# A two-layer trunk on eight cores: opening loads reordered, one low part moved ahead of the weight sums, last stores and some weight loads held back, last low parts all on VectorE

## The chip, the cores and the metric

The kernel runs on the 8 cores of one Trainium2 chip. Each core computes 128 of the 1,024 tokens, from a window of up to 1,024 rows that ends with its own; no core waits for another. The time is the device time of the slowest core, in microseconds (us). In the program text `pe` is TensorE (PE), `act` ScalarE (ACT), `dve` VectorE (DVE), `pool` GpSimd (POOL) and `sp` SyncE (SP). SP and POOL request the DMA transfers, each in the order of its own queue.

## The reference

Two layers. Layer 0 mixes tokens by trailing means over 2, 4, 8 and 16 positions with a linear map per group of channels and a scale per channel; layer 1 by retention with four heads. A gated MLP with a causal convolution of width 3 follows in each layer, and there is a root-mean-square norm before and after every part.

```python
def pool_mixer(h, w_groups, scale):
    ...
    y = jnp.einsum('bsgc,gcd->bsgd', diff, w_groups.astype(jnp.float32)).reshape(b, s, d)
    return (y * scale.astype(jnp.float32)).astype(h.dtype)

def conv_glu(h, w_up, conv_w, conv_b, w_down):
    u = h @ w_up
    ...
    gate, val = jnp.split(c, 2, axis=-1)
    return (jax.nn.silu(gate) * val) @ w_down

def reference(x, ...):
    for layer in range(DEPTH):
        h = rms_norm(x, gains[0])
        m = pool_mixer(...) if layer % 2 == 0 else retention(...)
        x = x + rms_norm(m, gains[1])
        h = rms_norm(x, gains[2])
        f = conv_glu(h, w_up[layer], conv_w[layer], conv_b[layer], w_down[layer])
        x = x + rms_norm(f, gains[3])
    return x
```

d is 1024 and the MLP is 2816 wide, in 22 column tiles of 128 for gate and value each.

## The kernel before

**Splits.** Most products of the first layer and of the last one are done in three passes. A matrix is kept as a high part (ScalarE copies it to the narrow form, `split_w` and its like on `act`) and a low part (the matrix less its high part, on VectorE, or on GpSimd for every third slice of the last product, `gpsimd_splits`). `three` (L956 to L958) multiplies high by high, low by high and high by low.

**Opening.** SP requests the eight token tiles `x_p` and their mixing tables in turn; behind the first come the edge rows and small tables, behind the second `cols` and the pooling maps `pw_raw` in two halves. POOL requests the scale row (`pool_scale_b`) once the edge rows are in, and two gain rows once the first half of the maps is in. VectorE multiplies maps by scale row and gains (L1843), ScalarE makes `pw_hi`, POOL `pw_lo` (L744), then TensorE projects tile 0 (`pool_project(0)`). After that a loop over m runs the tiles as a pipeline: mixing of tile m+1, projection of tile m, norms and residual of earlier ones. ScalarE takes the sum of squares of tile 3 (`first_root(3)`) ahead of the root of tile 0's projection (L1434).

**First MLP.** Slices s = 0 to 43 of the up-projection alternate gate and value. The first `CLASSIC` = 2 column tiles are plain products (slices 0 to 3), the other 20 are done with seven half-size products each from sums of weight blocks and sums of tokens: GpSimd combines tokens (`combine_tokens`), VectorE makes the weight sums (`sum_weights`) and the low parts. Between the two kinds VectorE works through one long list in program order: sums for i = 2, their low parts, low parts of slices 2 and 3, taps of the convolution (`classic_taps`), low parts of the combined tokens (L1898), and in the first pass of the loop the taps and gated product of tile 1 ahead of the addition L1973, for which TensorE's fifth product of the pass waits (`GOT_V`).

**Down-projection.** 77 steps, 11 for each of seven products in the order 1, 6, 7, 5, 4, 2, 3. A step needs token blocks that come back through DRAM: `store_gated` on POOL stores each gated tile i, its halves and, by adding DMAs, their sums (`sum_scr`), an even tile with five DMAs, an odd one with five more that end with two adding DMAs between DRAM buffers. Product 1 (steps 0 to 10) reads only the second half of even tiles; product 6 (steps 11 to 21) reads `sum_scr[2]`, which for a block is complete only behind the first of the odd tile's two DMAs between DRAM buffers. A step is 12 matmuls, three for each of four token tiles. SP requests a step's loads (`load_step`) four steps ahead, when `ring_split` frees the slot. From step 5 on, two steps in three also load blocks for a weight difference (`w_difference`, `w_corner`), made by VectorE (L1760), and such a load waits for the difference made two before it.

**Retention.** Weights stream through `w_raw`, `w_own` and `raw_more`. Behind the keys POOL loads the eight token tiles `h_f`, which ScalarE and VectorE or GpSimd split; the gate products j = 0 to 7 run meanwhile, and ScalarE's list alternates high parts of tiles 4 to 7 with the Silu of gates 0 to 3, so that gates 4 and 5 are read behind tile 7. Gate products 6 and 7 wait for them (`gate_slice`). SP requests the weights of gates 8 to 11 (slices 145 to 148) when gates 0 to 3 are done.

**End.** The last product takes 22 slices in four slots, six matmuls each.

## Time and profile before

| | us |
|---|---|
| median of 3 runs | 1142.63 (1141.15 to 1143.8) |
| time of the profiled execution | 1139.32 |
| its span on the slowest core (core 2) | 1137.5 |
| spans of the eight cores | 1128.4 to 1137.5 |
| TensorE busy | 1089.3, 96% |
| VectorE, ScalarE, GpSimd busy | 756.6, 476.6, 333.6 |
| mean granted TensorE clock, by core | 0.982 to 0.986 |

All views are of core 2. TensorE is busy through nearly the whole span, so the time is the sum of its work and of the pauses in it; a pause can also be followed by a stretch at the lower of the two levels of its clock.

### The profile page before, as it was taken

To read this page: it belongs to the slowest core of one execution; us is meant where nothing else is said; L and a number is where in the kernel's file an instruction comes from. 1 tells how busy PE (TensorE), PEld (TensorE's weight loads), DVE (VectorE), ACT (ScalarE), POOL (GpSimd) and SP (SyncE) were. 2 spreads that over 40 slices of the span, in tenths; PEclk is the share of its full clock that TensorE was granted. 3 is DMA by queue.
4 is the path that set the end of the run, shared out by engine and by line. 5 is a ranking of instruction groups with operands and counts; after the bars stand their busy time and mean duration, and the time that the engine had idled before them with its cause. 6 is when DMAs were issued, how large, how long until landed. Compare 5 with 4: busy or idle time off the path is not lost.

```text
span 1137.5 us, 15721 instructions; the slowest of 8 cores (1128.4 to 1137.5 us)
## 1 busy us (share of the span) xinstructions
PE 1089.3 (96%) x6252; PEld 956.7 (84%) x6252; DVE 756.6 (67%) x943; ACT 476.6 (42%) x702; POOL 333.6 (29%) x347
## 2 busy tenths in 40 slices
PE   5997999999999999998999999989997999999997
PEld 5987788888888888886788888888887999999995
DVE  3698788989888888875766869773445101423357
ACT  3863444444444444443543456551115211124365
POOL 1459236455456356211000004010014000301244
PEclk8899999999999999998999999999998999999999
DMA  9731265554554645459858866743329316978881
GB/s 259 225 126 37 84 153 120 148 120 133 141 131 136 155 120 149 107 156 250 241 165 240 249 216 208 217 168 111 130 92 316 115 71 217 346 248 282 296 307 46
DMA packets 71330, 200.02 MB, mean 176 GB/s; under 512 B 8344, under 2 KB 9752, under 8 KB 71256
## 3 DMA queue, kind: packets, MB, share of 16 engines
q1 hardware_dynamic: 51448, 140.50, 39.0%
q0 software_dynamic: 19808, 58.50, 19.1%
q8 instruction: 50, 0.82, 0.3%
q14 instruction: 24, 0.20, 0.1%
HBM read 162.01 MB, written 42.73 MB: 180 GB/s over the span
## 4 chain that ended last, share of the span: by engine, by line
PE 81%; DVE 8%; DMA 6%; ACT 2%; POOL 1%; issue 1%; SPq 1%; DVEq 0%; ACTq 0%
PE ps L956 21%; PE ps L958 21%; PE ps L957 21%; PE ps L1220 15%; DMA w_corner<-in_weights 2%; DMA h_f<-h_scratch 2%; DVE ring_lo L1780 1%; PE ps L1262 1%; PE ps L1015 1%; PE ps L992 1%; DMA x_edge<-in_x 1%; DMA pool_scale_b<-in_pool_scale 1%; DVE a_lo L1806 1%; DVE y_st L1789 1%; DVE y_st L1794 1%
## 5 line engine op out<-in xcount | busy, mean ns | idle before, releaser
L956 PE MATMUL ps<-a_hi,w_hi 128*128 128x512 f32 (+1 forms) x416 | 150.3, 361 | 5.0 <-DVE w_lo L1751 5.0
L957 PE MATMUL ps<-a_lo,w_hi 128*128 128x512 f32 (+1 forms) x416 | 148.9, 358 | 0.0
L958 PE MATMUL ps<-a_hi,w_lo 128*128 128x512 f32 (+1 forms) x416 | 148.7, 358 | 0.0
L956 PE MATMUL ps<-ring_hi 128*128 128x512 f32 x308 | 122.0, 396 | 7.4 <-DVE ring_lo L1778 7.2
L958 PE MATMUL ps<-ring_hi,ring_lo 128*128 128x512 f32 x308 | 120.9, 392 | 0.0
L957 PE MATMUL ps<-ring_lo,ring_hi 128*128 128x512 f32 x308 | 120.9, 392 | 0.0
L1877 DVE SCALAR_TENSOR_TENSOR conv<-u_t,cols,conv 128x1023 f32<-128x1023 f32 x80 | 103.4, 1293 | 19.1 <-ACT conv L1499 17.5
L956 PE MATMUL ps<-t_hi,sum_hi 128*128 128x512 f32 x240 | 93.4, 389 | 0.0
L957 PE MATMUL ps<-t_lo,sum_hi 128*128 128x512 f32 x240 | 93.4, 389 | 0.0
L958 PE MATMUL ps<-t_hi,sum_lo 128*128 128x512 f32 x240 | 93.4, 389 | 0.0
L956 PEld LDWEIGHTS ps<-a_hi,w_hi 128*128 128x128 f32 x416 | 78.9, 190 | 16.8 <-issue 5.2
L958 PEld LDWEIGHTS ps<-a_hi,w_lo 128*128 128x128 f32 x416 | 79.0, 190 | 11.5
L957 PEld LDWEIGHTS ps<-a_lo,w_hi 128*128 128x128 f32 x416 | 79.0, 190 | 11.2
L1515 ACT ACTIVATE sum_hi<-sum_f 128x1024 fp32r<-128x1024 f32 x20 | 21.2, 1062 | 135.2 <-DVE sum_f L1922 135.2
L956 PEld LDWEIGHTS ps<-ring_hi 128*128 128x128 f32 x308 | 58.5, 190 | 21.9 <-DVE ring_lo L1778 9.3
L1430 ACT ACTIVATE ring_hi<-w_raw 128x1024 fp32r<-128x1024 f32 x44 | 46.5, 1060 | 58.4 <-PE ps L958 26.1
L1751 DVE TENSOR_TENSOR w_lo<-w_raw,w_hi 128x1024 fp32r<-128x1024 f32 x32 | 43.3, 1353 | 41.2 <-ACT w_hi L1409 41.2
L958 PEld LDWEIGHTS ps<-ring_hi,ring_lo 128*128 128x128 f32 x308 | 58.4, 190 | 12.3
L957 PEld LDWEIGHTS ps<-ring_lo,ring_hi 128*128 128x128 f32 x308 | 58.5, 190 | 12.0
L1780 DVE TENSOR_TENSOR ring_lo<-w_raw,ring_hi 128x1024 fp32r<-128x1024 f32 x44 | 59.9, 1369 | 13.0 <-ACT ring_hi L1430 12.9
L2224 DVE SCALAR_TENSOR_TENSOR conv_g<-ps,cols,conv_g 128x128 f32<-128x128 f32 x84 | 29.5, 351 | 41.9 <-ACT conv_g L1719 40.4
L1499 ACT ACTIVATE conv<-u_t,cols 128x1024 f32<-128x1024 f32 x40 | 49.8, 1246 | 16.1 <-DVE u_t L1982 11.1
(299 smaller groups left out, 2584.3 us busy)
## 6 DMA issues: line engine op xcount, KB each, us to landing
w_raw<-in_weights SPq DMA_DIRECT2D x94, 512.0 KB, 5.0
raw_more<-in_weights SPq DMA_DIRECT2D x48, 512.0 KB, 7.0
sum_scratch<-conv POOLq DMA_DIRECT2D x66, 256.0 KB, 4.8
w_own<-in_weights SPq DMA_DIRECT2D x32, 512.0 KB, 5.5
w_raw<-sum_scratch SPq DMA_DIRECT2D x44, 256.0 KB, 3.2
w_raw<-in_weights SPq DMA_DIRECT2D x44, 256.0 KB, 4.4
w_raw<-g_scratch SPq DMA_DIRECT2D x33, 256.0 KB, 3.9
g_scratch<-conv POOLq DMA_DIRECT2D x11, 512.0 KB, 5.9
```

The costliest lines, as they stand in the source:

```text
L956: mm(dst, lhs[0], rhs[0], start=start, stop=False, skip_group_check=more)
L957: mm(dst, lhs[0], rhs[1], start=False, stop=False, skip_group_check=more)
L958: return mm(dst, lhs[1], rhs[0], start=False, stop=stop, skip_group_check=more)
L992: last = pe.transpose(pair(bank)[:, k * P:(k + 1) * P], src[:, k * P:(k + 1) * P], ident)
L1220: ins = mm(dst, raw_of(s)[:, k * P:(k + 1) * P], rhs(k), start=first and k == 0, stop=last and k == KT - 1)
L1430: run(hi[:, :], raw, ACT.Copy).then_inc(ring_hi_done, 1)
L1499: run(conv[i % 2][:, z, :], src, ACT.Identity, scale=taps[:, 0, 2, tile:tile + 1], bias=taps[:, 0, 3, tile:tile + 1]).then_inc(tap_done, 1)
L1515: run(sum_hi[:, SUM2:SUM3 + 1, :], sum_f[:, SUM2:SUM3 + 1, :], ACT.Copy).then_inc(sub_hi_done, 1)
L1751: tt(lo, raw_of(s), f32(hi), ALU.subtract).then_inc(split_dve, 1)
L1780: tt(lo[:, :], raw, f32(hi[:, :]), ALU.subtract).then_inc(ring_split, 1)
L1877: ins = stt(out=dst[:, z, back:], in0=src[:, 0:SEQ - back], scalar=taps[:, 0, 2 - back, tile:tile + 1], in1=dst[:, z, back:], op0=ALU.mult ...
L2224: ins = stt(out=mine, in0=up_of(n)[:, HALO - back:OWN - back], scalar=taps[:, 1, 2 - back, tile:tile + 1], in1=mine, op0=ALU.mult, op1=ALU ...
```

## The change

Five parts. (1) POOL requests the scale row first of all, and SP requests `cols` and the maps right behind tile 0, ahead of the edge rows and tile 1. On VectorE, ScalarE and TensorE the scaling, high parts and projection of tile 0 move ahead of the edges and the mixing of tile 1; the two gain rows now wait for the edge rows. (2) `sum_weights` is cut in two, and slice 2's high part on ScalarE and low part on VectorE go between the first sum and the rest; slice 3's go ahead of the taps, slice 6's behind those of `w22`. (3) For the last even gated tile (i = 20) POOL holds all stores but the first until down-projection step 10 has ended (`LATE_STORES` = 11), and with them all stores of tile 21 behind in its queue; SP waits for that first store alone where it loads product 1's last block. (4) SP requests the weights of gates 8 to 11 only when all eight `h_f` tiles have landed. (5) `gpsimd_splits` is always false.

```diff
+LATE_STORES = 11
...
 def gpsimd_splits(s):
-    return s >= DOWN1 and (s - DOWN1) % 3 == 2
+    return False
...
+                if s == GATE0 + 2 * RAW_BASE:
+                    for t in range(TT):
+                        sp.wait_ge(x_in[t], 32)
                 sp.dma_start(raw_of(s), weights[stored_slice(s)]).then_inc(raw_full[slot], 16)
...
-                    sp.wait_ge(g_stored[0], EVEN_STORES * k + 64)
+                    sp.wait_ge(g_stored[0], EVEN_STORES * k + (64 if k < KD - 1 else 16))
...
+            pool.dma_start(pool_scale_b[:, :], row(pool_scale)).then_inc(scale_in, 16)
             pool.wait_ge(edge_in, 16)
-            pool.dma_start(pool_scale_b[:, :], row(pool_scale)).then_inc(scale_in, 16)
-            pool.wait_ge(pw_in[0], 16)
...
                     pool.dma_start(g_scr[i][:, half1], src[:, half1]).then_inc(g_stored[0], 16)
+                    if i == FT - 2:
+                        pool.wait_ge(slice_done, DOWN0 + LATE_STORES)
                     pool.dma_start(sum_scr[3][j], src[:, half0]).then_inc(g_stored[0], 16)
...
             keep_busy(SECOND_IDLE, 5)
+            pool_project(0)
             pe.wait_ge(small_in, 16)
             mix_edges()
             pool_mix(1)
-            pool_project(0)
...
-                if i + 1 < FT:
+                if CLASSIC < i < FT - 1:
                     split_w(2 * i + 2)
...
             subtract_weights(CLASSIC)
+            sum_halves(CLASSIC)
+            split_w(2)
             sum_weights(CLASSIC)
             low_sums(CLASSIC)
             low_sum1(CLASSIC)
-            split_w(2)
+            split_w(3)
             classic_taps(0, 0)
-            split_w(3)
```

VectorE ahead of the first slice that needs a new low part, before; `sum_f` are weight sums, `w_lo` the low part of slice 2:

```order
L1914 TENSOR_TENSOR sum_f<-w_raw 128x512 [waits tr_done,raw_full1,raw_full0]
L1920 TENSOR_TENSOR sum_f<-w_raw 128x512
L1922 TENSOR_TENSOR sum_f<-sum_f,w_raw 128x512 [waits dve_chain]
L1924 TENSOR_TENSOR sum_f<-w_raw,sum_f 128x512 [waits w_summed]
L1904 TENSOR_TENSOR sum_lo<-sum_f,sum_hi 128x1024 [waits w_summed,sub_hi_done]
L1928 TENSOR_TENSOR sum_lo<-sum_f,sum_hi 128x512 [waits sub_hi_done]
L1751 TENSOR_TENSOR w_lo<-w_raw,w_hi 128x1024 [waits w_hi_done]
L1877 SCALAR_TENSOR_TENSOR conv_74<-ps,cols,conv_74 128x1023 [waits tap_done]
```

The same place with the change:

```order
L1918 TENSOR_TENSOR sum_f<-w_raw 128x512 [waits tr_done,raw_full1,raw_full0]
L1924 TENSOR_TENSOR sum_f<-w_raw 128x512
L1756 TENSOR_TENSOR w_lo<-w_raw,w_hi 128x1024 [waits w_hi_done]
L1930 TENSOR_TENSOR sum_f<-sum_f,w_raw 128x512 [waits dve_chain]
L1932 TENSOR_TENSOR sum_f<-w_raw,sum_f 128x512 [waits w_summed]
L1908 TENSOR_TENSOR sum_lo<-sum_f,sum_hi 128x1024 [waits w_summed,sub_hi_done]
L1936 TENSOR_TENSOR sum_lo<-sum_f,sum_hi 128x512 [waits sub_hi_done]
L1756 TENSOR_TENSOR w_lo<-w_raw,w_hi 128x1024 [waits w_hi_done]
L1881 SCALAR_TENSOR_TENSOR conv_74<-ps,cols,conv_74 128x1023 [waits tap_done]
```

The low part of slice 2 moved up past four operations, and the one of slice 3 (last `w_lo` of the second piece) past two taps.

POOL at the stores of gated tiles 20 (`conv_74`) and 21 (`conv_75`), before:

```order
L784 DMA g_scratch<-conv_74 128x512 [waits mult_done]
L785 DMA sum_scratch<-conv_74 128x512
L786 DMA sum_scratch<-conv_74 128x512
L787 DMA sum_scratch<-conv_74 128x512
L789 DMA sum_scratch<-conv_74 128x512 [waits g_stored0]
L791 DMA sum_scratch<-conv_75 128x512 [waits mult_done]
L792 DMA g_scratch<-conv_75 128x1024
L793 DMA sum_scratch<-conv_75 128x512
L795 DMA sum_scratch<-sum_scratch 128x512 [waits g_stored1]
L798 DMA sum_scratch<-sum_scratch 128x512 [waits sums_stored]
```

With the change:

```order
L786 DMA g_scratch<-conv_74 128x512 [waits mult_done]
L789 DMA sum_scratch<-conv_74 128x512 [waits slice_done]
L790 DMA sum_scratch<-conv_74 128x512
L791 DMA sum_scratch<-conv_74 128x512
L793 DMA sum_scratch<-conv_74 128x512 [waits g_stored0]
L795 DMA sum_scratch<-conv_75 128x512 [waits mult_done]
L796 DMA g_scratch<-conv_75 128x1024
L797 DMA sum_scratch<-conv_75 128x512
L799 DMA sum_scratch<-sum_scratch 128x512 [waits g_stored1]
L802 DMA sum_scratch<-sum_scratch 128x512 [waits sums_stored]
```

No store moved in the queue; the second one of tile 20 has got a wait, and eight DMAs stand behind it.

SP's first requests, before:

```order
L660 DMA x_p<-in_x 128x1024
L661 DMA mix_m_111<-in_pool_tables 128x512
L664 DMA x_edge<-in_x 128x1x1024
L665 DMA edge_m<-in_edge_tables 128x448
L666 DMA small<-in_small_tables 128x131
L660 DMA x_p<-in_x 128x1024
L661 DMA mix_m_111<-in_pool_tables 128x512
L668 DMA cols<-in_columns 128x392
L672 DMA pw_raw<-in_pool_w 128x4x256 x2
L660 DMA x_p<-in_x 128x1024
L661 DMA mix_m_111<-in_pool_tables 128x512
```

With the change:

```order
L665 DMA x_p<-in_x 128x1024
L666 DMA mix_m_111<-in_pool_tables 128x512
L668 DMA cols<-in_columns 128x392
L671 DMA pw_raw<-in_pool_w 128x4x256 x2
L673 DMA x_edge<-in_x 128x1x1024
L674 DMA edge_m<-in_edge_tables 128x448
L675 DMA small<-in_small_tables 128x131
L665 DMA x_p<-in_x 128x1024
L666 DMA mix_m_111<-in_pool_tables 128x512
L665 DMA x_p<-in_x 128x1024
L666 DMA mix_m_111<-in_pool_tables 128x512
```

`cols` and both halves of the maps moved ahead of the edge rows, small tables and tile 1.

## Rows read from the trace of the kernel before

**Rows 1.** Who waited for whom, TensorE, whole span: us in total, times, longest.

```profile
PE ps L1220 <- ACT gates L1658: 7.6, 2, 6.9
...
PE ps L956 <- DVE ring_lo L1778: 7.2, 5, 3.7
...
PE ps L956 <- POOL pw_lo L744: 6.0, 2, 5.3
...
PE ps L956 <- DVE w_lo L1751: 5.0, 1, 5.0
...
PE ps L956 <- POOL w_lo_down L896: 1.0, 1, 1.0
```

**Rows 2.** Timeline of the opening, all engines: start us, us, what [idle before].

```profile
12.21 0.70 POOL L728 DMA_DIRECT2D pool_scale_b<-in_pool_scale  x1 [11.78 <-DMA x_edge<-in_x]
...
22.34 1.67 DVE L1843 SCALAR_TENSOR_TENSOR pw_raw<-pw_raw,cols,pool_scale_b 128x256 f32<-128x256 f32 x4 [5.64 <-DMA pool_scale_b<-in_pool_scale]
...
27.70 2.51 POOL L744 TENSOR_TENSOR pw_lo<-pw_raw,pw_hi 128x512 fp32r<-128x512 f32 x2 [1.03 <-ACT pw_hi L1476]
...
28.98 0.33 SPq L660 DMA_DIRECT2D x_p<-in_x  x1
...
31.99 1.02 ACT L1434 ACTIVATE junk<-ps 128x1024 bf16<-128x1024 f32 x1 [0.84 <-PE ps L958]
```

**Rows 3.** Busy time by window, first 13 us; last columns clock, DMA share, GB/s.

```profile
0.00:13.00 13.00, 7.35 (x48) 6.96 (x48) 2.05 (x5) 5.02 (x8) 0.89 (x5) 1.00 0.81 208
```

**Rows 4.** Timeline from the weight sums to the first pass of the loop.

```profile
95.04 1.78 DVE L1920 TENSOR_TENSOR sum_f<-w_raw 128x512 f32<-128x512 f32 x1
...
100.04 1.05 ACT L1409 ACTIVATE w_hi<-w_raw 128x1024 fp32r<-128x1024 f32 x1
...
104.06 2.28 DVE L1751 TENSOR_TENSOR w_lo<-w_raw,w_hi 128x1024 fp32r<-128x1024 f32 x1
...
120.53 2.60 DVE L1877 SCALAR_TENSOR_TENSOR conv<-ps,cols,conv 128x1023 f32<-128x1023 f32 x2 [4.64 <-ACT conv L1499]
...
140.94 0.68 DVE L1973 TENSOR_TENSOR u_t<-ps,base_t 128x512 f32<-128x512 f32 x1
```

**Rows 5.** Timeline, POOL and VectorE around the first steps of the down-projection.

```profile
493.03 0.81 POOL L798 DMA_DIRECT2D sum_scratch<-sum_scratch  x1 [3.71 <-DMA sum_scratch<-sum_scratch]
...
512.29 0.69 DVE L1932 TENSOR_TENSOR u_t<-ps,base_t 128x512 f32<-128x512 f32 x1
...
539.40 0.82 POOL L798 DMA_DIRECT2D sum_scratch<-sum_scratch  x1 [8.04 <-DMA sum_scratch<-sum_scratch]
...
588.76 0.55 POOL L863 DMA_DIRECT2D x_st<-x_scratch  x1 [4.57 <-PE ps L958]
...
599.63 0.53 POOL L863 DMA_DIRECT2D x_st<-x_scratch  x1 [4.91 <-PE ps L958]
```

**Rows 6.** DMA issues of the page, the loads of token sums: count, KB, us to landing.

```profile
w_raw<-sum_scratch SPq DMA_DIRECT2D x44, 256.0 KB, 3.2
```

**Rows 7.** Timeline around the gate products, TensorE and ScalarE.

```profile
865.60 3.85 PE L1220 MATMUL ps<-own,w_own 128*128 128x130 f32 x32 [0.67 <-ACT gates L1658]
...
871.06 1.06 ACT L1663 ACTIVATE h_hi<-h_f 128x1024 fp32r<-128x1024 f32 x1 [1.28 <-DMA h_f<-h_scratch]
...
875.08 1.06 ACT L1663 ACTIVATE h_hi<-h_f 128x1024 fp32r<-128x1024 f32 x1 [2.37 <-DMA h_f<-h_scratch]
...
876.36 6.25 PE L1220 MATMUL ps<-own,w_own 128*128 128x130 f32 x32 [6.92 <-ACT gates L1658]
```

**Rows 8.** Busy time by window, behind the pause of the gate products.

```profile
874.00:882.00 8.00, 5.64 (x28) 5.64 (x29) 8.00 (x6) 2.88 (x7) 2.77 (x1) 0.57 0.76 284
```

**Rows 9.** Timeline of the last product, TensorE and GpSimd.

```profile
1115.10 0.47 PE L956 MATMUL ps<-w_hi_down,g_hi 128*128 128x512 f32 x1
...
1119.60 0.47 PE L956 MATMUL ps<-w_hi_down,g_hi 128*128 128x512 f32 x1
...
1120.71 3.23 POOL L896 TENSOR_TENSOR w_lo_down<-raw_more,w_hi_down 128x1024 fp32r<-128x1024 f32 x1 [1.26 <-ACT w_hi_down L1409]
```

More of the change, by code:

```diff
@@ L654, in load @@
                     return
+                if s == GATE0 + 2 * RAW_BASE:
+                    for t in range(TT):
+                        sp.wait_ge(x_in[t], 32)
                 sp.dma_start(raw_of(s), weights[stored_slice(s)]).then_inc(raw_full[slot], 16)
+            maps = pool_w.rearrange("g (c p) n -> p (g c) n", p=P)
             for t in range(TT):
@@ L662, in _ @@
                 if t == 0:
+                    sp.dma_start(cols[:, :], columns).then_inc(cols_in, 16)
+                    for n in range(2):
+                        part = slice(KT // 2 * n, KT // 2 * (n + 1))
+                        sp.dma_start(pw_raw[:, part, :], maps[:, part, :]).then_inc(pw_in[n], 16)
                     last_rows = x.rearrange("(t s) c -> t s c", s=P)[:, P - WMAX:, :]
@@ L666, in _ @@
                     sp.dma_start(small[:, :], small_tables).then_inc(small_in, 16)
-                if t == 1:
-                    sp.dma_start(cols[:, :], columns).then_inc(cols_in, 16)
-                    maps = pool_w.rearrange("g (c p) n -> p (g c) n", p=P)
-                    for n in range(2):
-                        part = slice(KT // 2 * n, KT // 2 * (n + 1))
-                        sp.dma_start(pw_raw[:, part, :], maps[:, part, :]).then_inc(pw_in[n], 16)
             first_half, second_half = slice(0, HALF), slice(HALF, d)
@@ L1466, in _ @@
             pool_high(0)
+            for g in range(G):
+                ks = slice(g * GC, (g + 1) * GC)
+                act.wait_ge(pw_scaled, g + 1)
+                run(pw_hi[:, ks, :], pw_raw[:, ks, :], ACT.Copy).then_inc(pw_hi_done, 1)
             act.wait_ge(edge_in, 16)
@@ L1472, in _ @@
             pool_high(1)
-            for g in range(G):
-                ks = slice(g * GC, (g + 1) * GC)
-                act.wait_ge(pw_scaled, g + 1)
-                run(pw_hi[:, ks, :], pw_raw[:, ks, :], ACT.Copy).then_inc(pw_hi_done, 1)
             first_root(2)
@@ L1560, in _ @@
                 if i == CLASSIC:
+                    split_w(2 * i + 2)
                     silu(1)
@@ L1828, in _ @@
             scale_table(0)
-            pool_low(0)
-            dve.wait_ge(edge_root, 1)
-            chain.mark(dve.reciprocal(stat[:, 2, 6:7], stat[:, 1, 7:8]))
-            chain.wait()
-            dve.wait_ge(edge_table_in, 16)
-            dve.tensor_scalar(edge_mix[:, :], edge_m[:, :], stat[:, 2, 6:7], None, ALU.mult).then_inc(edge_scaled, 1)
-            scale_table(1)
             dve.wait_ge(cols_in, 16)
@@ L1846, in _ @@
                 if g == 1:
-                    pool_low(1)
+                    pool_low(0)
+            dve.wait_ge(edge_root, 1)
+            chain.mark(dve.reciprocal(stat[:, 2, 6:7], stat[:, 1, 7:8]))
+            chain.wait()
+            dve.wait_ge(edge_table_in, 16)
+            dve.tensor_scalar(edge_mix[:, :], edge_m[:, :], stat[:, 2, 6:7], None, ALU.mult).then_inc(edge_scaled, 1)
+            scale_table(1)
+            pool_low(1)
             scale_table(2)
@@ L1914, in subtract_weights, with sum_halves, sum_weights @@
                 tt(sum_f[:, SUM3, :], gate[:, 0:HALF], val[:, 0:HALF], ALU.subtract)
-            def sum_weights(i):
-                gate, val = raw_of(2 * i), raw_of(2 * i + 1)
+            def sum_halves(i):
+                val = raw_of(2 * i + 1)
                 wait_product(dve, i - 1, MADE5)
                 chain.mark(tt(sum_f[:, SUM1, :], val[:, 0:HALF], val[:, HALF:d], ALU.add))
+            def sum_weights(i):
+                gate = raw_of(2 * i)
                 chain.wait()
@@ L1934, in _ @@
             subtract_weights(CLASSIC)
+            sum_halves(CLASSIC)
+            split_w(2)
             sum_weights(CLASSIC)
@@ L1937, in _ @@
             low_sum1(CLASSIC)
-            split_w(2)
+            split_w(3)
             classic_taps(0, 0)
-            split_w(3)
             classic_taps(0, 1)
@@ L1956, in _ @@
                     older_taps(i - 1, 0, u_t[:, 0, :], 2 * i)
-                if i + 1 < FT:
+                if CLASSIC < i < FT - 1:
                     split_w(2 * i + 2)
@@ L1968, in _ @@
                 else:
+                    split_w(2 * i + 2)
                     classic_taps(1, 1)
@@ L1979, in _ @@
                 if i + 1 < FT:
+                    sum_halves(i + 1)
                     sum_weights(i + 1)
```

## Prediction

> **What bounds the kernel now.** I read the granted clocks and spans of the cores first, then who waited for whom on TensorE, then the timeline around each long wait. TensorE is busy for 1089.3 of 1137.5 us, so the time is its work plus its pauses, and a change is worth the pauses it takes away and what a pause drags behind it. The waits fall into places that the five parts touch [rows 1]: the pooling maps' low part in the opening (6.0 us), the low part of slice 2 (5.0), the low parts of the down-projection's steps (7.2), the Silu of the gate products (7.6), a low part by GpSimd in the last product (1.0). The other cores show the same waits within a few us, so I take core 2 as the measure.
>
> What a pause drags behind it can be seen at the gate products [rows 7]: 32 records of products took 3.85 us ahead of the pause of 6.92 us and 6.25 behind it, and the mean granted clock from 874 to 882 us is 0.57 [rows 8], that is mostly the lower level, 1.2 GHz of 2.4. The pause cost 6.9 + 2.4 us.
>
> **Part 1, the opening.** Scaling the maps starts at 22.34, behind 5.64 us of waiting for the scale row, which POOL had requested only at 12.21, when the edge rows were in [rows 2]. With the change it waits for tile 0, its table, `cols`, scale row and maps: 0.52 + 0.26 + 0.20 + 0.52 + 1.05 = 2.55 MB. The core moved 208 GB/s over its first 13 us [rows 3], 2.7 MB; so the maps are in at about 12.5, ten us earlier. That does not pass on whole. POOL makes the low parts behind its wait for the edge rows; those are now requested behind the maps and land at (2.55 + 0.52) MB, near 15. Four low parts at 1.25 each [rows 2] end near 21, the projection near 22, against 31.99 less its 0.84 of waiting: 31.15. Now the edges and the mixing of tile 1, which were done ahead of it, follow. And ScalarE reads tile 3 before the root of tile 0: tile 3 landed at 28.98, where SP requests the next but one [rows 2]; a read like that of 1.02 us and its root, 1.5 in all, put it at 30.5, 1.5 us earlier than now. Tile 3 itself may land 1 or 2 us sooner, as the gain rows no longer compete with it. Bounds: 0 (tile 3 later by the bytes put ahead of tile 1) and 4. I take **2.5**.
>
> **Part 2, the seam.** VectorE's first sums end at 96.8; then come 7.3 us of sums and low parts up to 104.06, and 2.28 us for the low part of slice 2, for which TensorE waits 5.0 us, from 101.4 to 106.4 [rows 1, 4]. Moved up, that low part waits only for ScalarE's high part, which needs slice 0 done: no later than 100.04, where ScalarE starts it behind other work without a pause, and as TensorE works until 101.4 and slice 1's last 24 products, half as wide as a step's, take 24 x 2.72 / 24 = 2.7 us, near 98.7. So it ends between 101 and 103, and TensorE's wait shrinks to 0.4 or so. But VectorE has the same list of work left, and the fifth product of the loop's first pass waits for its operation at 140.94. What counts is VectorE's idle time up to there: before, 4.64 us for a tap of slice 2 [rows 4], which goes when TensorE is 5 us earlier; with the change, some 2.9 (96.8 to 99.7) ahead of the high part. The net is 4.64 - 2.9 = 1.7 us; the other 3 us of TensorE's lead turn into a pause at the fifth product. Bounds: -0.5 if that pause drags the lower clock behind it as in rows 8, and 4 if VectorE runs quicker where GpSimd's combining no longer meets it. I take **1.7**.
>
> **Part 3, the stores.** A step of the down-projection takes (599.63 - 588.76) / 4 = 2.72 us, and step 24 starts at 588.76. From 512.29 on, 24 steps would take 65.2 us; they took 76.5. So 11.2 us are lost [rows 5]: 7.2 in waits for low parts [rows 1], the rest in slow products behind them. VectorE waits there for `w_corner` blocks, and they land late because they share the DMA engines with POOL's stores: an adding DMA between DRAM buffers took 8.04 us to land here against 3.71 one tile pair earlier [rows 5]. With nine of the ten stores held, the blocks should be in time and nearly all 11.2 us go.
>
> The price comes at step 21, the first to read the last pair's sum. Step 10 ends at 512.3 + 29.9 = 542.2; step 21 could start 27.2 us later. In between lie: eight requests at about 0.65 us, 5.3; three landings one behind another (three stores; three stores; an adding DMA), each 3.71 to 8.04, so 11.1 to 24.1; the load of the sum, 3.2 [rows 6]; and five half-size copies and subtractions at 0.6, 3.0. That is 22.6 to 35.6 us: no wait at best, 8.4 at worst. As SP stands still while it waits for the sum, the last landing should be a quick one: 5.3 + 7 + 7 + 3.7 + 6.2 = 29.2, a wait of 2.0. I add 1.5 for slow products behind it and 1 for loads of the second product that the stores now meet. Gain **6.7**; bounds 0 (11.2 less 8.4 and 2.8 of lower clock and contention) and 11.2.
>
> Here a rule speaks against the change. In the rows, stores and loads slow each other by a factor of 2 (8.04 against 3.71). The Trainium skill, DMA: Bandwidth & Descriptors, section on queues, rings and completion order, says that each DMA engine goes round between the queue rows that have work, a packet at a time, so that POOL's stores take up to half of every engine wherever they stand. By that rule they only take their half from the second product's loads instead of the first one's; this is rival 1.
>
> **Part 4, gate weights.** The Silu of gates 4 and 5 is read behind tiles 6 and 7, for which ScalarE waited 1.28 and 2.37 us [rows 7], as eight weight slices share the engines with them. Without slices 145 to 152 in flight those waits go: 3.6 us, and the pause shrinks from 6.92 to about 3. Whether the clock still falls is open; I take more than half of the 2.4 us: **5.2**. Bounds: 2.5 (tiles still late behind slices 141 to 144) and 6.5. The held weights are needed at gate 8, behind two mixing products of 24 matmuls each, some 9 us after the landing of tile 7, if they were late, each us would count.
>
> **Part 5, last low parts.** GpSimd's low part took 3.23 us [rows 9], and TensorE's third steps came every 4.50 us where 18 products at 2.72 / 12 make 4.1: 0.3 to 0.4 lost four times, and the wait of 1.0 [rows 1]. VectorE does the low part in between 1.2 (twice the 0.68 of a half-size one) and 2.28 [rows 4]; alone, it should stay near 1.2, under the 1.36 us of a step. Gain **2.0**, bounds 0 (VectorE just too slow) and 2.8.
>
> **Sum.** 2.5 + 1.7 + 6.7 + 5.2 + 2.0 = 18.1. The profiled execution took 1139.3, so 1121.2; the median of the runs is 3.3 above it: **1124.5 us**.
>
> **Rivals.**
> 1. The held stores only change place: landings near 8 us, step 21 waits 8 us and part 3 gives nothing. For it: 8.04 us is what such a landing takes beside loads [rows 5], and the second product has loads too. Against it: a step of that product loads 256 KB less. 1124.5 + 6.7 = **1131**.
> 2. Opening and seam pass nothing on, as tile 3 and VectorE's list set them: 1124.5 + 4.2 = **1129**.
> 3. No change in all (within 2.3 us of 1142.6): every stage gives its pause back one stage on. Nothing after the gates shows idle that could take 5 us, so I hold it unlikely.
> 4. Slower: the held chain decides. It would cost more than all else brings (11.4 + 11.2 us) if step 21 waited over 22 us, with landings of 12 us and more each; at 15 us each, the chain is 5.3 + 45 + 6.2 = 56.5 us, the wait 29, part 3 loses 20 instead of gaining 6.7, and the time is **1151**. No landing in the rows is above 8.04 [rows 5].
>
> **How the numbers follow.** Forecast (parts as summed, 1118 to 1128): 0.52. All better than taken (part 3 whole, the clock kept): 0.08, 1116 to 1118. Rival 1: 0.22. Rival 2: 0.10. Rival 3: 0.04. Rival 4: 0.04. The range 1116 to 1134 leaves out the last two and the tails of the others. 0.2% (2.3 us) is about what a measurement can tell from no change: faster 0.92, same 0.04, slower 0.04.
>
> **What would show it.** Map scaling starts near 12 us and the first root of a projection near 29.5; TensorE's wait for slice 2's low part is under 1 us and a new one of 2 to 4 us stands ahead of the fifth product at about 135; no waits in steps 5 to 10, and one at step 21; step 24 starts some 7 us sooner after step 0; the gates' pause is about 3 us; no GpSimd in the last product and 4.1 us per three steps. A step 21 wait over 6 us, or a gate pause still over 5, would make the number wrong.

## The result: 1135.06 us, 1.1 us above the range

| | before | changed |
|---|---|---|
| median, us (4 runs each) | 1142.13 (1141.15 to 1143.8) | 1135.06 (1130.64 to 1135.64) |
| ratio to before | 1 | 0.9923, 95% interval 0.9906 to 0.994 |
| profiled execution, us | 1139.32 | 1135.14 |
| span of the slowest core | 1137.5 (core 2) | 1133.3 (core 5) |
| mean span of the eight cores | 1133.3 | 1125.8 |

The change is faster, as forecast, but by 7.1 us between the medians (8.8 by the ratio) where 18.1 were forecast. In some executions one half of the cores is granted a lower clock and takes longer; the runs of this table agree within 0.5% per kernel and are not of that kind, and below such executions are left out where they would fall on the half that is compared. The waits of TensorE on the slowest core of the changed kernel, to be held beside [rows 1] (us in total, times, longest):

```profile
PE ps L960 <- POOL pw_lo L746: 10.8, 1, 10.8
PE ps L960 <- DVE ring_lo L1783: 9.9, 5, 5.2
PE ps L960 <- issue: 4.0, 1, 4.0
PE ps L1019 <- DVE mix L1826: 4.0, 2, 3.2
...
PE ps L1224 <- ACT gates L1663: 3.1, 1, 3.1
...
PE ps L960 <- DVE w_lo L1756: 0.3, 1, 0.3
```

The gates' wait (7.6 before) and that for slice 2's low part (5.0) have gone down as forecast, and GpSimd's 1.0 of the last product is gone. But the wait for the pooling maps' low part is 10.8 instead of 6.0, and the one for the ring's low part 9.9 instead of 7.2. The wait for the ring's low part is one core's: core 2 has 6.5 us in it and the other six 3.3 to 4.6, against 5.7 to 7.2 on the cores of the kernel before.

One core is therefore no measure. I took the same points of the program on all eight cores and averaged them:

| mean of 8 cores, us | before | changed |
|---|---|---|
| first root of a projection (L1434, now L1438) | 30.98 | 34.93 |
| first weight sums (L1914, now L1918) | 91.57 | 96.76 |
| from there to step 0 of the down-projection | 419.3 | 417.9 |
| step 0 (VectorE's L1932, now L1940) to step 28 (GpSimd's fourth load of `x_st`) | 86.35 | 84.13 |
| from there to the first mixing product behind the gates | 281.1 | 275.3 |
| from there to the last product | 215.6 | 215.2 |
| last product to the end | 39.4 | 36.5 |

So the opening is a loss of 5.2 us where a gain of 2.5 was forecast, and the stores bring 2.2 here instead of 6.7. The other parts come out near the forecast. Before and changed are one execution each here.

**The opening.** Timeline of the changed kernel on core 5 (start us, us, what, idle before), beside [rows 2]:

```profile
10.80 1.68 DVE L1839 SCALAR_TENSOR_TENSOR pw_raw<-pw_raw,cols,pool_scale_b 128x256 f32<-128x256 f32 x4 [3.95 <-DMA pw_raw<-in_pool_w]
11.71 0.63 ACT L1474 ACTIVATE pw_hi<-pw_raw 128x512 fp32r<-128x512 f32 x1 [1.70 <-DVE pw_raw L1839]
18.30 0.54 POOL L732 DMA_DIRECT2D gain_post<-in_norm_gain  x1 [16.33 <-DMA x_edge<-in_x]
19.47 4.96 POOL L746 TENSOR_TENSOR pw_lo<-pw_raw,pw_hi 128x512 fp32r<-128x512 f32 x4
20.88 0.55 PE L960 MATMUL ps<-pw_hi,a_hi 128*128 128x256 f32 x1 [10.81 <-POOL pw_lo L746]
26.14 2.17 PE L1007 MATMUL ps<-edge_mix,x_edge 128*128 128x112 f32 x16
28.15 1.96 PE L1019 MATMUL ps<-mix,x_p 128*128 128x128 f32 x16
30.55 1.02 ACT L1461 ACTIVATE a_hi<-ps 128x1024 fp32r<-128x1024 f32 x1 [1.28 <-PE ps L1025]
31.47 1.05 ACT L1455 ACTIVATE junk<-x_p 128x1024 bf16<-128x1024 f32 x1
32.84 1.04 ACT L1455 ACTIVATE junk<-x_p 128x1024 bf16<-128x1024 f32 x1
34.20 1.00 ACT L1438 ACTIVATE junk<-ps 128x1024 bf16<-128x1024 f32 x1
```

The maps are scaled at 10.8 us here and at 12.0 in the mean of the cores, where 12.5 was forecast. Then GpSimd stands behind its wait for the edge rows until 18.3. The projection of tile 0 runs from 20.9 to 26.1, and only then come the edges, the mixing of tile 1 and its high part (30.55, on core 2 before at 20.10). ScalarE's reads of tiles 2 and 3 stand behind that high part, and the root of tile 0 behind them. Tile 3 had landed at 27.7, before that high part had even begun, so it set nothing.

**The seam**, beside [rows 4]: VectorE's low part of slice 2 ends at 103.65 and TensorE waits 0.26 us for it. The operation at the fifth product is at 139.95, 44.5 us behind the first sums instead of 47.6, and TensorE's pause of 4.02 us stands right ahead of it ("issue" means that the profile names no releaser).

```profile
101.79 1.86 DVE L1756 TENSOR_TENSOR w_lo<-w_raw,w_hi 128x1024 fp32r<-128x1024 f32 x1 [2.87 <-ACT w_hi L1413]
103.80 0.47 PE L960 MATMUL ps<-a_hi,w_hi 128*128 128x512 f32 x1 [0.26 <-DVE w_lo L1756]
139.95 0.68 DVE L1983 TENSOR_TENSOR u_t<-ps,base_t 128x512 f32<-128x512 f32 x1
140.74 0.76 PE L960 MATMUL ps<-t_hi,w_hi 128*128 128x512 f32 x1 [4.02 <-issue]
```

**The stores**, beside [rows 5], on core 5:

```profile
547.03 0.56 POOL L789 DMA_DIRECT2D sum_scratch<-conv  x1 [43.53 <-issue]
554.73 0.90 POOL L793 DMA_DIRECT2D sum_scratch<-conv  x1 [6.07 <-DMA sum_scratch<-conv]
555.85 1.23 POOL L796 DMA_DIRECT2D g_scratch<-conv  x1
568.17 0.87 POOL L799 DMA_DIRECT2D sum_scratch<-sum_scratch  x1 [10.54 <-DMA sum_scratch<-conv]
568.28 0.69 DVE L1765 TENSOR_TENSOR w_difference<-w_difference,w_corner 128x512 f32<-128x512 f32 x1 [6.29 <-DMA w_corner<-in_weights]
570.83 0.79 PE L960 MATMUL ps<-ring_hi 128*128 128x512 f32 x1 [5.15 <-DVE ring_lo L1783]
573.36 0.81 POOL L802 DMA_DIRECT2D sum_scratch<-sum_scratch  x1 [4.32 <-DMA sum_scratch<-sum_scratch]
```

The three stores of the odd tile take 10.5 us to land, and a `w_corner` block that was requested at 558.2 lands behind them, at 568.3. TensorE waits 5.15 us for what is made of it, at about step 18. On this core the load of the last sum does not hold TensorE: SP waits 9.8 us for that sum (until 573.1), and the load is still in time for step 21. On core 2 it is not. There SP waits 11.6 us, and ScalarE and TensorE stand for what is loaded then:

```profile
577.44 0.63 ACT L1426 ACTIVATE ring_hi<-w_raw 128x512 fp32r<-128x512 f32 x1 [6.08 <-DMA w_raw<-sum_scratch]
579.97 0.79 PE L960 MATMUL ps<-ring_hi 128*128 128x512 f32 x1 [2.28 <-DVE ring_lo L1783]
```

Cores 1, 3 and 7 have the same wait with 1.45, 1.23 and 1.31 us, the other four none. That is 0.8 us in the mean of the cores.

**The gates**, beside [rows 7, 8]: the pause is 3.08 us, the 32 records behind it take 5.50 us (6.25 before), and the mean granted clock from 874 to 882 us is 0.79 instead of 0.57.

```profile
875.78 5.50 PE L1224 MATMUL ps<-own,w_own 128*128 128x130 f32 x32 [3.08 <-ACT gates L1663]
...
874.00:882.00 8.00, 6.22 (x40) 6.22 (x41) 7.95 (x5) 4.00 (x12) 3.45 (x2) 0.79 0.75 244
```

In the last product GpSimd no longer works, and TensorE takes 4.17 us for three steps with their 18 products (4.50 in [rows 9]).

### The profile page after: what moved, and what is told of

It reads as the page before. It is cut to its first block, busy times and chain, and to the rows that moved or that the text cites. A ratio compares the mean times of both kernels' runs of the same rounds, so it can differ in the third digit from the quotient of the medians.

```text
span 1133.3 us, 15725 instructions; the slowest of 8 cores (1120.3 to 1133.3 us)
## 1 busy us (share of the span) xinstructions
PE 1086.8 (96%) x6252; PEld 956.3 (84%) x6252; DVE 763.1 (67%) x950; ACT 476.2 (42%) x702; POOL 313.8 (28%) x340
## 4 chain that ended last, share of the span: by engine, by line
PE 83%; DVE 7%; DMA 6%; ACT 2%; issue 1%; SPq 1%; POOL 0%; DVEq 0%; POOLq 0%; ACTq 0%
PE ps L960 21%; PE ps L962 21%; PE ps L961 21%; PE ps L1224 15%; DMA w_corner<-in_weights 3%; DMA x_edge<-in_x 1%; DVE ring_lo L1785 1%; PE ps L1019 1%; DMA h_f<-h_scratch 1%; PE ps L1266 1%; PE ps L996 1%; DVE y_st L1794 1%; DVE y_st L1799 1%; DVE a_lo L1811 1%; DVE w_lo L1756 1%
## 5 line engine op out<-in xcount | busy, mean ns | idle before, releaser
L1434 ACT ACTIVATE ring_hi<-w_raw 128x1024 fp32r<-128x1024 f32 x44 | 46.6, 1060 | 57.8 <-PE ps L962 37.5
L1413 ACT ACTIVATE w_hi<-w_raw 128x1024 fp32r<-128x1024 f32 x32 | 33.7, 1053 | 61.2 <-DMA w_raw<-in_weights 33.6
```

The lines of the kernel that those rows point to most:

```text
L1413: run(split_of(s)[0], raw_of(s), ACT.Copy).then_inc(w_hi_done, 1)
L1434: run(hi[:, :], raw, ACT.Copy).then_inc(ring_hi_done, 1)
```

## Experiments

The four chips that these ran on (A to D) granted a lower clock than the first, mostly to cores 4 to 7, so the median of the slowest core tells little there. I compare the mean span of cores 0 to 3 with that of the kernel before on the same chip and in the same rounds. Each kernel has 5 to 12 executions in it, the kernel before 7 to 32; the standard error of a difference stands in brackets. The points of the program are read from each run's trace as above. The changed kernel itself ran on chips A and D. What is held against it on B and C takes for granted that it would have measured the same there.

**Undone one at a time.** Chip A had again, no_open, no_stores and gain_behind.

> The changed kernel once more, as the measure for the three kernels beside it. Every theory expects the 1135.06 us and the ratio 0.992 to the kernel before that the first runs gave, within 0.3%; a ratio of 0.990 or 0.994 would still be the same kernel.

> The changed kernel with its opening (requests and the order on TensorE, VectorE and ScalarE) put back as before. Theory (the new opening loses time: the first weight sums came at 96.76 us in the mean of the cores against 91.57 before, as the edges and the mixing of tile 1 stand behind the projection of tile 0): the 5.2 us come back, so about 1130 us, ratio 0.988, and the first root of tile 0's projection is back from 34.9 to 31.0 us. Rival (the stages behind make up for a late opening, as VectorE's list sets the seam): 1134 to 1136, ratio 0.992 to 0.994.

The requests on SP and GpSimd, and the order on VectorE, ScalarE and TensorE, are put back. Here is TensorE's part:

```
             pool_mix(0)
             keep_busy(SECOND_IDLE, 5)
-            pool_project(0)
             pe.wait_ge(small_in, 16)
             mix_edges()
             pool_mix(1)
+            pool_project(0)
```

> The changed kernel with the stores of the last pair no longer held back. Theory (the held stores mostly change place: step 0 to step 28 became 2.2 us shorter in the mean of the cores, and one core waits 5.2 us for the low part ahead of step 21 behind a w_corner block of 5.4 us): about 2 us slower than the changed kernel, 1137, ratio 0.9945. Rival 1 (the forecast: the hold brings 6.7 us): 1142, ratio 0.999. Rival 2 (the slowest core loses by the hold, so that the program gains nothing by it): 1133 to 1135, ratio 0.992 or below.

```
-                    if i == FT - 2:
-                        pool.wait_ge(slice_done, DOWN0 + LATE_STORES)
...
-                    sp.wait_ge(g_stored[0], EVEN_STORES * k + (64 if k < KD - 1 else 16))
+                    sp.wait_ge(g_stored[0], EVEN_STORES * k + 64)
```

> The changed kernel with GpSimd's requests for the two gain rows, and with them its wait for the edge rows, moved behind its four low parts of the maps. Theory (that wait, which ended at 18.3 us while the first high part was made by about 12.3, is what made the opening late): the low parts end near 17.5 instead of 24.4, the projection of tile 0 ends near 20 instead of 26.1, the first root of its projection is at 30 instead of 34.2, and the time is 4 us less than that of the changed kernel, 1131, ratio 0.989. Rival A (the tiles' landings set the opening: tile 1 at 20.6, tile 3 at 27.7 us): the root comes at 32 to 34 and the time is 1133 to 1135. Rival B (the half clock of the first projection decides, its work runs from 20.9 to 26.1 at a granted clock of 0.50, and it would be as slow earlier): low parts early, but the projection still takes 5 us, root at 31, time 1132.

```
-            pool.wait_ge(edge_in, 16)
-            pool.dma_start(gain_post[:, :], row(norm_gain[0, 1])).then_inc(gain_in, 16)
-            pool.dma_start(gain_pre[:, :], row(norm_gain[0, 2])).then_inc(gain_in, 16)
             for g in range(G):
                 ...
                 tt(pw_lo[:, ks, :], pw_raw[:, ks, :], f32(pw_hi[:, ks, :]), ALU.subtract).then_inc(pw_split, 1)
+            pool.wait_ge(edge_in, 16)
+            pool.dma_start(gain_post[:, :], row(norm_gain[0, 1])).then_inc(gain_in, 16)
+            pool.dma_start(gain_pre[:, :], row(norm_gain[0, 2])).then_inc(gain_in, 16)
```

Measured, as differences of the mean span from the kernel before (1151.5 us): again -9.6 (0.7), no_open -13.5 (0.6), no_stores -4.3 (0.7), gain_behind -13.3 (1.0) us. So the opening costs the changed kernel 3.9 us, the held stores bring 5.3, and moving GpSimd's wait gives 3.7 of the opening's loss back. The first weight sums stand at 96.5 us in again, at 92.0 in no_open and at 92.0 in gain_behind. The theory of no_open holds in direction (5.2 expected), and that of gain_behind in its time, but its root comes at 31.7 in the mean and not at 30. Of the stores I had expected 2 and got 5.3: the 87.8 us from step 0 to step 28 without the hold (six cores) against 83.5 with it say nearly as much (4.3). Why the same stretch had become only 2.2 shorter on the first chip is open.

In gain_behind (core 0) the low parts begin at 12.15, not at 19.47. They end at 18.4 and the projection of tile 0 at 19.9, about when the edge rows are read (17.52):

```profile
12.15 2.71 POOL L742 TENSOR_TENSOR pw_lo<-pw_raw,pw_hi 128x512 fp32r<-128x512 f32 x2 [10.20 <-ACT pw_hi L1474]
17.21 0.58 PE L960 MATMUL ps<-pw_hi,a_hi 128*128 128x256 f32 x1 [1.07 <-POOL pw_lo L742]
17.52 1.06 ACT L1455 ACTIVATE junk<-x_edge 128x1024 bf16<-128x1024 f32 x1 [0.92 <-DMA x_edge<-in_x]
19.94 3.08 PE L1007 MATMUL ps<-edge_mix,x_edge 128*128 128x112 f32 x16
25.25 1.02 ACT L1461 ACTIVATE a_hi<-ps 128x1024 fp32r<-128x1024 f32 x1 [1.28 <-PE ps L1025]
29.08 1.00 ACT L1438 ACTIVATE junk<-ps 128x1024 bf16<-128x1024 f32 x1
```

The root is at 29.1 here, where the forecast had it (29.5). But on four of the eight cores it is at 33.6 to 34.4, as the edge rows land up to 4 us later there (on core 1 they are read at 21.88). There the edge rows set the opening.

**The other three parts, and two variants.** On chip B:

> The changed kernel with the opening of before in all but one thing: GpSimd requests the scale row at once, not behind the edge rows, and its wait for the maps stands ahead of the gain rows. Theory (in the changed opening it was not the order of requests but what stood behind GpSimd's wait that cost; before, scaling started at 22.3 us after a wait of 5.6 us for this row, so it can start near 17, but the first root of tile 0's projection is held by tile 3's landing at 29 us and the reads behind it): the root at 29.5 to 31 us, the first weight sums 0 to 1.5 us ahead of the 91.96 us that they have with the opening of before, 4.5 to 6 us ahead of the changed kernel, and the time 4 to 5 us below that of the changed kernel, near 1130.5 on a chip like the first, ratio 0.988. Rival (the wait of 5.6 us was passed on whole): the root at 26 to 27 us, the time 8 us below that of the changed kernel, 1127, ratio 0.985.

GpSimd's requests, against those of the kernel before:

```
+            pool.dma_start(pool_scale_b[:, :], row(pool_scale)).then_inc(scale_in, 16)
             pool.wait_ge(edge_in, 16)
-            pool.dma_start(pool_scale_b[:, :], row(pool_scale)).then_inc(scale_in, 16)
             pool.wait_ge(pw_in[0], 16)
```

> The changed kernel without the wait for the eight token tiles ahead of the last eight gate weight slices. Theory (the forecast, and step 28 to the first mixing product behind the gates became 5.7 us shorter in the mean of the cores): 5.5 us slower than the changed kernel, ratio 0.997 where the changed kernel has 0.992. Rival (only the 3.6 us for which ScalarE waited for tiles come and go, the lower clock stays): ratio 0.995.

```
-                if s == GATE0 + 2 * RAW_BASE:
-                    for t in range(TT):
-                        sp.wait_ge(x_in[t], 32)
```

> The changed kernel with the low parts of slices 2 to 4 and the sums of the first weights in the order of before. Theory (the new pause of 4 us ahead of the fifth product gives back most of what slice 2's low part frees; first weight sums to step 0 became 1.4 us shorter in the mean of the cores): 1.5 us slower than the changed kernel, ratio 0.9935. Rival A (the part is worth the 3.4 us that stand at the fifth product's operation): ratio 0.995. Rival B (it is worth nothing): ratio 0.992.

On ScalarE and VectorE slices 2 to 4 are split where they were before, here on VectorE:

```
             subtract_weights(CLASSIC)
-            sum_halves(CLASSIC)
-            split_w(2)
             sum_weights(CLASSIC)
             low_sums(CLASSIC)
             low_sum1(CLASSIC)
-            split_w(3)
+            split_w(2)
             classic_taps(0, 0)
+            split_w(3)
```

> The changed kernel with the last pair's stores held for 5 steps of the down-projection instead of 11 (the one store that the first product reads counts on a semaphore of its own). Theory 1 (the stores cost what they meet: the first product loads a column block more a step than the second): stores in steps 5 to 16 cost 1 to 3 us more than in steps 11 to 21, so step 0 to step 28 takes about 85.5 us against 83.5 held for 11 steps and 87.8 unheld, and the ratio is 0.994 where the changed kernel has 0.992. Theory 2 (they hurt only where VectorE and ScalarE have no work in reserve, in the first steps after step 0, and the chain of landings then ends well ahead of step 21, which takes the wait of up to 9.8 us of the load queue away): 82 us, ratio 0.9905. Theory 3 (forecast's rival: they only change place): 83.5 us, ratio 0.992.

```
-LATE_STORES = 11
+LATE_STORES = 5
...
-                    sp.wait_ge(g_stored[0], EVEN_STORES * k + (64 if k < KD - 1 else 16))
+                    if k < KD - 1:
+                        sp.wait_ge(g_stored[0], EVEN_STORES * k + 64)
+                    else:
+                        sp.wait_ge(g_first, 16)
```

Against the kernel before (1162.4 us): scale_first -11.5 (0.4), no_gates -5.4 (0.5), no_seam -7.4 (0.7), late5 -6.2 (0.5) us. The ratios with their intervals are 0.9928 (0.9894 to 0.9963), 0.9948 (0.9917 to 0.998), 0.9917 (0.9882 to 0.9952) and 0.995 (0.9913 to 0.9987). Against the changed kernel's -9.6 (the same on chip A and chip D) the gates' hold is worth 4.2 us (5.5 expected) and the seam 2.2 (1.5 expected). The intervals of these ratios all take in the changed kernel's 0.9923, so the two values rest on the mean spans of different chips, with about 1 us of error each. Holding the stores for 5 steps instead of 11 loses 3.4 of their 5.3 us, a little more than the 1 to 3 that my first theory gave them. Step 0 to step 28 takes 87.2 us there, as long as without the hold; that rules out the second theory and the third.

late5 shows why. The wait of no_stores has only moved. First core 2 of no_stores, then core 2 of late5:

```profile
530.61 0.87 POOL L796 DMA_DIRECT2D sum_scratch<-sum_scratch  x1 [8.08 <-DMA sum_scratch<-conv]
535.43 0.69 DVE L1762 TENSOR_TENSOR w_difference<-w_difference,w_corner 128x512 f32<-128x512 f32 x1 [7.05 <-DMA w_corner<-in_weights]
537.38 0.80 PE L957 MATMUL ps<-ring_hi 128*128 128x512 f32 x1 [4.42 <-DVE ring_lo L1780]
```

```profile
551.62 0.87 POOL L803 DMA_DIRECT2D sum_scratch<-sum_scratch  x1 [10.77 <-DMA sum_scratch<-conv]
553.47 0.69 DVE L1769 TENSOR_TENSOR w_difference<-w_difference,w_corner 128x512 f32<-128x512 f32 x1 [6.34 <-DMA w_corner<-in_weights]
556.03 0.79 PE L964 MATMUL ps<-ring_hi 128*128 128x512 f32 x1 [4.87 <-DVE ring_lo L1787]
```

On this core, each time three stores are in flight together, one `w_corner` block keeps VectorE waiting 6 to 7 us and TensorE stands 4 to 5 us. Over cores 0 to 5 the longest such wait of a core is 2.2 to 4.4 us in no_stores and 2.1 to 4.9 in late5. Such blocks are loaded at eleven of the steps 5 to 20. With 11 steps held the burst meets only the last few of them: core 5 of the first chip pays, cores 0 and 1 hardly (at most 1.8 us).

The held stores pay because they then meet fewer blocks for which something waits. The Trainium skill, DMA: Bandwidth & Descriptors, section on queues, rings and completion order, says that a DMA engine goes round between the queues that have work, so that stores take their share of it wherever they stand. The traces of no_stores and late5 agree, with 4.42 and 4.87 us at two places.

In scale_first I was wrong. The root is at 32.6 us in the mean, 1.2 later than in no_open (31.4), which has the opening of before, and the first weight sums are 1.6 later and not 0 to 1.5 earlier. In the mean of the cores VectorE starts to scale the maps at 19.3 instead of 21.1. But the edge rows are read at 14.6 instead of 12.3, beside the load of the scale row, and with them tile 1 comes later. The second half of the maps stands behind the low part of tile 1 in VectorE's list, and starts at 25.2 instead of 23.8. So the wait of 5.64 us for the scale row was not what held the opening.

**The last product, the edges, and fewer stores at once.** On chip C:

> The changed kernel with every third low part of the last product back on GpSimd. Theory (the forecast's mechanism: GpSimd's low part of 3.2 us held the third steps; from the first matmul of the last product to the end it took 39.4 us before and 36.5 in the changed kernel, in the mean of the cores): 2.9 us slower than the changed kernel; ratio 0.9945 where the changed kernel has 0.992. Rival (the end of the kernel hides it, only the wait of 1.0 us counts): 1 us slower, ratio 0.993.

```
-    return False
+    return s >= DOWN1 and (s - DOWN1) % 3 == 2
```

> The kernel with the gain rows' requests behind GpSimd's low parts, and in addition the edge rows and their tables requested ahead of the maps instead of behind them. In gain_behind the maps' low parts were done by 18.4 to 21.1 us, but the edge rows landed at 17.5 us on one half of the cores and at 21.9 on the other, and what follows them set the first root at 29 us on the one half and at 34 on the other. Theory (the edges and tile 1 behind the first projection are the second cause): the root comes at 28 to 30 us on all cores, the first weight sums at 90 us against 91.9, the time 1.5 to 2 us below that of gain_behind, near 1129 on the first chip, ratio 0.987. Rival (the landings just change places, and the maps land 2 us later): the root at 31 to 32 us, sums at 92, ratio 0.988 to 0.989.

```
+                    sp.dma_start(x_edge[:, :], last_rows).then_inc(edge_in, 16)
+                    sp.dma_start(edge_m[:, :], edge_tables).then_inc(edge_table_in, 16)
+                    sp.dma_start(small[:, :], small_tables).then_inc(small_in, 16)
                     for n in range(2):
...
-                    sp.dma_start(x_edge[:, :], last_rows).then_inc(edge_in, 16)
-                    sp.dma_start(edge_m[:, :], edge_tables).then_inc(edge_table_in, 16)
-                    sp.dma_start(small[:, :], small_tables).then_inc(small_in, 16)
```

> The changed kernel with the held stores in two parts: behind 11 steps only the four that the sum for step 21 is made of, behind 21 steps the other six. Unheld, the stores cost TensorE one wait of 3.6 to 4.4 us in steps 6 to 10; held for 5 steps one of 3.7 to 4.9 in steps 14 to 17; held for 11, one of 0.3 to 5.2 at steps 17 to 21. Theory (the wait is for the corner blocks of the weights' differences, which are loaded up to step 20, and the ten stores between them are what makes them late): fewer stores beside them and the rest behind the last of them take most of it away; step 0 to step 28 takes 80 to 81.5 us against 83.5 for the changed kernel, ratio 0.990. Rival A (the chain of landings for step 21 is what counts, not the blocks): it becomes shorter by one landing too, but the blocks stay late: 82.5 to 83.5, ratio 0.9915. Rival B (the stores at steps 21 to 28 make the loads of the third product late): 84 or more, ratio 0.993.

The new function for the last pair, with REST_STORES = 21; its first four stores count on a semaphore of their own, and the waits elsewhere are fitted to that:

```
+                pool.wait_ge(slice_done, DOWN0 + LATE_STORES)
+                pool.dma_start(sum_scr[1][j], even[:, half0]).then_inc(g_last, 16)
+                pool.dma_start(sum_scr[2][j], even[:, half1]).then_inc(g_last, 16)
+                pool.wait_ge(g_last, 48)
+                pool.dma_start(sum_scr[1][j], odd[:, half0], accum_op=ALU.add).then_inc(g_last, 16)
+                pool.wait_ge(g_last, 64)
+                pool.dma_start(sum_scr[2][j], sum_scr[1][j], accum_op=ALU.add,
+                               max_dma_last_dim=4 * HALF).then_inc(sums_stored, 16)
+                pool.wait_ge(slice_done, DOWN0 + REST_STORES)
+                pool.dma_start(sum_scr[3][j], even[:, half0]).then_inc(g_stored[0], 16)
...
```

Against the kernel before (1145.1 us): no_splits -7.7 (0.5), edge_ahead -8.7 (0.5), split_stores -12.5 (0.4) us. Held against -9.6 again, VectorE's low parts are worth 1.9 us (2.9 expected), and splitting the held stores brings 2.9 more than the changed kernel has. Step 0 to step 28 takes 80.9 us there, and from 540 us on VectorE waits at most 2.30 us for a block on its core 0:

```profile
548.61 0.90 POOL L793 DMA_DIRECT2D sum_scratch<-conv  x1 [5.50 <-DMA sum_scratch<-conv]
553.05 0.69 DVE L1794 TENSOR_TENSOR w_difference<-w_difference,w_corner 128x512 f32<-128x512 f32 x1 [2.30 <-DMA w_corner<-in_weights]
554.52 0.84 POOL L795 DMA_DIRECT2D sum_scratch<-sum_scratch  x1 [5.01 <-DMA sum_scratch<-conv]
```

edge_ahead went against my theory: in the mean the root is at 34.3 and the sums at 95.7, 3.7 us later than in gain_behind. The maps are scaled at 15.42 us on core 0 instead of 10.52, and from there everything goes one behind another: root at 33.44, 18.0 us behind the scaling, as in gain_behind (10.52 and 29.08: 18.6). In the kernel before it was 9.7 (22.34 to 31.99, core 2), since edges and tile 1 were done while the maps were under way. The means of the cores are 17.3 us in edge_ahead, 19.8 in gain_behind and 9.9 in the kernel before.

**Together, and the opening alone.** On chip D:

> The changed kernel with the gain rows requested behind GpSimd's low parts, and the held stores in two parts (behind 11 and behind 21 steps). The first was worth 3.6 us in the mean span of cores 0 to 3, the second brings step 0 to step 28 from 83.5 to 80.9 us. Theory (they touch different stages and add up): 6 to 7 us below the changed kernel, ratio 0.986 or 0.987 to the kernel before; first weight sums at 92 us, step 0 to step 28 81 us. Rival (an earlier opening meets the later stages as before and the gains overlap): ratio 0.989.

> The changed kernel with the opening of before, and the held stores in two parts. Theory: the opening of before and the one with the gain rows behind the low parts are worth the same (first weight sums at 91.96 us in both), so this is as fast as best1 within 1 us, ratio 0.986 or 0.987. Rival (the spread of the first root over the cores, 28.7 to 34.4 us in the one and 29.7 to 33 in the other, makes the slowest core's time differ): best2 1 to 2 us faster than best1.

> The kernel before with the new opening alone. Theory (the opening is a loss by itself, whatever follows it): 4 to 5 us slower than the kernel before, ratio 1.004, first weight sums at 96.5 us against 91.6. Rival A (the loss stands only against the new seam, as VectorE's list of before takes up a late opening): ratio 1.000 to 1.001, step 0 as before. Rival B (the forecast's sign): ratio 0.998.

> The changed kernel once more, beside the three others on the same chip: ratio 0.992 to the kernel before, first weight sums at 96.6 us, step 0 to step 28 83.5 to 84.1 us.

best1 is gain_behind with the stores of split_stores, best2 is no_open with them, only_open is the kernel before with the opening's hunks. Against the kernel before (1165.3 us): best1 -14.9 (0.6), best2 -14.8 (0.6), only_open +2.9 (0.9), again2 -9.6 (0.7) us; the medians were 1177.7, 1177.9, 1195.7 and 1185.2 against 1191.4. The new opening is a loss by itself, 2.9 us alone (4 to 5 expected) and 3.9 within the change. Both combinations beat both kernels, by 5.2 to 5.3 us over the changed one, and less than the 6 to 7 that a sum gives. What is missing is in the stores: step 0 to step 28 takes 83.4 us in best1 against 84.2 in again2, where 81 was expected. On this chip the down-projection was granted a lower clock:

```profile
510.00:590.00 80.00, 79.49 (x332) 65.58 (x331) 57.40 (x89) 37.75 (x65) 7.90 (x12) 0.93 0.77 234
```

This is core 0 of again2 (busy time of PE, PEld, DVE, ACT, POOL, then clock, DMA share, GB/s). TensorE is busy for 79.5 of 80 us at a mean clock of 0.93, so there was little waiting left to take away. On the first chip, core 0 of the changed kernel was busy for 76.7 us at 0.98. That the clock is why the gains do not add up was not tested.

## Why the prediction was wrong

| part | forecast | measured by undoing it, us |
|---|---|---|
| 1 opening | +2.5 (0 to 4) | -3.9 |
| 2 seam | +1.7 | +2.2 |
| 3 stores | +6.7 (0 to 11.2) | +5.3 |
| 4 gate weights | +5.2 | +4.2 |
| 5 last low parts | +2.0 | +1.9 |
| sum | 18.1 | 9.7 |

The five add up to 9.7 us, and the whole change measured 9.6 in the same way on two chips (with 0.4 to 1.0 of standard error on each). Parts 2, 4 and 5 were undone on chips without a run of the changed kernel, so the close agreement is partly luck; on the first chip the mean span of all cores fell by 7.5 us. Of the 8.4 us missing from the forecast, 6.4 are part 1, 1.4 part 3 and 1.0 part 4, less 0.5 that part 2 brought above its forecast.

**Part 1** failed in the step "ScalarE reads tile 3 before the root of tile 0". The prediction had the requests (scaling near 12.5, measured 12.0 in the mean) and even GpSimd's wait for the edge rows (near 15, measured 18.3 on core 5) with the four low parts behind it, and wrote that "the edges and the mixing of tile 1, which were done ahead of it, follow". It did not price that move: it took tile 3's landing as the last thing that ScalarE needs. But ahead of the reads of tiles 2 and 3 stands the high part of tile 1, and with it the work from the reading of the edge rows to that high part, which took 9.2 us on core 2 (11.93 to 21.12) and lay under the maps' loads before. So the lower bound of 0 was no bound. gain_behind and edge_ahead show it: 18 us lie between scaling and root in this order on core 0 even without GpSimd's wait, and 23.4 with it (core 5 of the changed kernel), against 9.7 in the old order. only_open shows that the loss is the opening's own. The rule to check was what stands ahead of each read in its engine's list, not only when its data lands. Rival 2 had the opening at nothing, none had it as a loss.

**Part 3** had the mechanism right, the bursts of stores making `w_corner` blocks late, but one term of its sum not. The wait at step 21, forecast at 2.0 us, came on four of the eight cores with 1.2 to 2.3; that term was sized high, if anything. But the waits for blocks did not vanish: the first 11 steps still have small ones (up to 1.4 us on core 5), and the last blocks of steps 17 to 20 meet the burst. All waits for the ring's low part together fell from 6.7 to 5.0 us in the mean of the cores. So the term that failed is "nearly all 11.2 us go". Rival 1 (they only change place) is true of a hold of 5 steps, and half true of single cores with 11.

**Part 2** was borne out by the trace: the wait of 0.26 where under 1 was forecast, and the new one of 4.0 where 2 to 4 were, ahead of the fifth product. How near its 1.7 is to the 2.2 says little at 1 us of error. **Part 4** too: a pause of 3.08 where about 3 was forecast, though undoing it on chip B cost 4.2, not 5.2 (on the first chip the mean of this stage fell by 5.8). **Part 5** came out at 1.9 for 2.0, with 4.17 us per three steps where I wrote 4.1.

## What to carry to other kernels

When a step is moved ahead of others in an in-order engine's list, cost what it now holds back, not only what it no longer waits for: the work that used to lie under its wait is now behind it. A burst of stores was cheapest where fewer loads that something waits for stood beside it, which is read off the list of loads, and here a burst cut in two was cheaper than a burst moved. Read a stage's gain as a mean over all cores; the slowest core alone here showed a wait of 9.9 us where the others had 3.3 to 6.5.

## What the runs showed of the hardware

A small VectorE operation took as long as GpSimd's work beside it, on all eight cores of the changed kernel (4.95 to 4.97 us). This is core 5 of the changed kernel, then core 0 of gain_behind, where GpSimd computed nothing at that moment:

```profile
19.73 4.96 DVE L1849 TENSOR_SCALAR edge_mix<-edge_m,stat 128x448 f32<-128x448 f32 x1
```

```profile
19.23 0.45 DVE L1849 TENSOR_SCALAR edge_mix<-edge_m,stat 128x448 f32<-128x448 f32 x1
```

4.96 us is also what GpSimd's four low parts took, from 19.47 on. The Trainium skill, SBUF — State Buffer, section Who interferes with whom, says that a VectorE operation in a mode that takes both port pairs and a GpSimd operation exclude each other for their whole length; the trace agrees as to the exclusion, and shows it over four operations of GpSimd in a row. It cost the opening nothing on core 5: the operation ends at 24.7, and TensorE is in the projection of tile 0 until 26.1 and starts the edges without a pause.
